# Forgetting attention: its output projection as seven products, and the last head sums between two halves of the values' projection

**Trace summary.** How to read it: one execution, slowest core, us unless ns; L and a number is a source line. 1 busy time by engine, 2 the same in 40 slices (tenths; PEclk the granted TensorE clock), 3 DMA queues, 4 the chain that set the end, 5 groups by cost and what they waited for, 6 DMA issues and landing times.

```text
span 3104.9 us, 42252 instructions
## 1 busy us (share of the span) xinstructions
PE 3003.0 (97%) x18102; PEld 2554.3 (82%) x18102; DVE 1768.4 (57%) x2317; ACT 649.4 (21%) x1184; POOL 412.3 (13%) x390
## 2 busy tenths in 40 slices
PE   6989999999899999989989999999999999999998
PEld 5878888888678888878778878888888777888887
DVE  4646645455454653531566668887556134877754
ACT  1311100021341110002336531221010164111201
POOL 2112210120001220020013301111120011111101
PEclk9999999999999999999999999999999999999999
DMA  4222231322102222212100022223222100222320
GB/s 120 68 66 83 82 109 55 96 69 68 41 14 83 94 82 77 87 56 69 61 1 4 4 91 82 82 82 102 75 82 82 55 1 19 68 92 94 102 75 28
DMA packets 207574, 209.50 MB, mean 67 GB/s; under 512 B 8996, under 2 KB 206332, under 8 KB 207388
## 3 DMA queue, kind: packets, MB, share of 16 engines
q1 hardware_dynamic: 207356, 206.76, 20.9%
q10 hardware_dynamic: 32, 0.03, 0.0%
HBM read 204.65 MB, written 2.10 MB: 67 GB/s over the span
## 4 chain that ended last, share of the span: by engine, by line
PE 91%; DVE 5%; ACT 2%; issue 1%; POOL 1%; SPq 1%; DMA 0%; POOLq 0%; DVEq 0%; ACTq 0%
PE pp L252 55%; PE pp L149 16%; PE pp L1179 4%; PE pp L2626 2%; PE pp L2606 1%; PE pp L1915 1%; PE pp L1284 1%; PE pp L1898 1%; PE pp L1574 1%; PE pp L1870 1%; PE pp L2655 1%; PE pp L1307 1%; PE pp L2278 1%; DVE arena L328 1%; DVE arena L1015 1%
## 5 line engine op out<-in xcount | busy, mean ns | idle before, releaser
L252 PE MATMUL pp<-arena 128*128 128x264 f32 (+1 forms) x8176 | 1800.6, 383 | 5.9 <-DVE arena L309 4.1
L252 PEld LDWEIGHTS pp<-arena 128*128 128x128 f32 x8176 | 1550.3, 190 | 254.8 <-DVE arena L309 5.5
L149 PE MATMUL pp<-arena 128*128 128x256 f32 (+5 forms) x2400 | 536.4, 384 | 10.7 <-DVE arena L1025 8.0
L149 PEld LDWEIGHTS pp<-arena 128*128 128x128 f32 (+4 forms) x2400 | 447.2, 187 | 96.0 <-issue 15.6
L810 POOL TENSOR_TENSOR sq<-sq 128x512 f32<-128x512 f32 (+1 forms) x48 | 80.6, 1680 | 741.9 <-ACT sq L790 739.0
L340 ACT COPY arena<-pp 128x528 f32<-128x528 f32 (+1 forms) x58 | 33.6, 580 | 584.4 <-PE pp L252 539.4
L328 DVE TENSOR_TENSOR arena<-arena 128x256 f32<-128x256 f32 (+4 forms) x172 | 145.6, 869 | 6.0 <-POOL arena L2507 2.4
L2433 ACT ACTIVATE arena<-arena,par 128x528 f32<-128x528 f32 x88 | 68.1, 821 | 385.8 <-DVE arena L2464 385.8
L2507 POOL TENSOR_TENSOR arena<-arena 128x528 f32<-128x528 f32 x44 | 72.1, 1638 | 494.5 <-DVE arena L2476 494.5
L1149 POOL TENSOR_TENSOR arena<-arena 128x1024 f32<-128x1024 f32 x32 | 83.4, 2607 | 324.8 <-ACT arena L1097 281.6
L1179 PE MATMUL pp<-arena 128*128 128x256 f32 (+1 forms) x576 | 125.7, 380 | 0.0
(11 more groups left out here) (290 smaller groups left out, 2830.1 us busy)
## 6 DMA issues: line engine op xcount, KB each, us to landing
arena<-in_mlp_w_dram SPq DMA_DIRECT2D x64, 1024.0 KB, 5.5
arena<-in_ffn_up_dram SPq DMA_DIRECT2D x44, 1024.0 KB, 5.1
arena<-in_ffn_down_dram SPq DMA_DIRECT2D x16, 1408.0 KB, 8.0
arena<-in_fox_w_in_dram SPq DMA_DIRECT2D x12, 1024.0 KB, 5.5
arena<-in_lru_w_in_dram SPq DMA_DIRECT2D x8, 1024.0 KB, 7.0
arena<-in_lru_w_out_dram SPq DMA_DIRECT2D x4, 1024.0 KB, 5.2
arena<-in_fox_w_out_dram SPq DMA_DIRECT2D x4, 1024.0 KB, 5.3
arena<-in_rw_wk_dram SPq DMA_DIRECT2D x4, 1024.0 KB, 7.6
```

Source lines behind the costliest of these rows:

```text
L149: mm = pe.matmul(bank[0:m, h, 0:r.shape[1]], slot[0:kp, kk, j * P:j * P + m], r, start=kt == 0, stop=kt == nk - 1)
L252: return pe.matmul(k.pp[seventh(k, name, n, i) % NB][:, j, 0:hw], stationary[i][:, kk, j * P:(j + 1) * P], moving[i][:, kk, :], start=kk = ...
```

**Starting point.**

- time, median of 3 runs: 3106.22 us (3105.04 to 3106.98)
- the profiled execution's own time: 3106.63 us
- span of its profile: 3104.9 us
- TensorE matmul (PE) busy: 3003.0 us, 97% of the span
- VectorE (DVE) busy: 1768.4 us, 57%
- ScalarE (ACT) busy: 649.4 us, 21%
- GpSimd (POOL) busy: 412.3 us, 13%
- mean granted TensorE clock: 0.99
- share of TensorE in the chain that ended last: 91%
- HBM read: 204.65 MB, 67 GB/s over the span

**Computes.**

```python
def fox_mixer(h, w_in, b_f, q_gain, k_gain, w_out):
    u = h @ w_in
    q, k, v, f_logit = jnp.split(u, [D_MODEL, 2 * D_MODEL, 3 * D_MODEL], axis=-1)
    q = rms_norm(heads(q), q_gain)
    k = rms_norm(heads(k), k_gain)
    v = heads(v)
    log_f = jax.nn.log_sigmoid((f_logit + b_f).astype(jnp.float32))
    c = jnp.cumsum(log_f, axis=1).transpose(0, 2, 1)
    ...
        s = s + cb[..., :, None] - c[:, :, None, :]
        s = jnp.where(k_pos[None, :] <= q_pos[:, None], s, NEG_INF)
        p = jax.nn.softmax(s, axis=-1)
        return jnp.einsum('bhqk,bhkd->bhqd', p.astype(v.dtype), v)
    ...
    return o @ w_out

# in first_block, for each layer
        x = x + mixed
        x = x + sq_relu_mlp(rms_norm(x, mlp_norm[layer]), mlp_w1[layer], mlp_w2[layer])
```

**Patch.** The values' projection is split in two stages of 512 columns, `fox_va` and `fox_vb`, and the product that sums the squares of the last key group stands between them, in the order of every engine (TensorE, ScalarE's root, VectorE's reciprocals and scalings). The output projection is planned as two pairs of column blocks with seven half-size products each; its weight sums and input sums are made by VectorE once all head outputs have been copied, its results are combined into `x` by VectorE, and the following norm gets its tiles two at a time. The semaphores that count weight sums and input sums are shared by all stages, with a base for each stage (`Steps`); in the other stages the diff changes nothing but that.

```diff
@@ -189,6 +189,26 @@
 ONE, TWO, SEVEN, SIX, FOUR, FIVE, THREE = range(7)
 
 
+class Steps:
+
+
+    def __init__(self, sem, base):
+        self.sem, self.base = sem, base
+
+    def wait(self, eng, n):
+        eng.wait_ge(self.sem, self.base + n)
+
+
+def weight_steps(k, groups):
+    k.n_weight_sums += 4 * groups
+    return Steps(k.weight_summed, k.n_weight_sums - 4 * groups)
+
+
+def input_steps(k, n):
+    k.n_input_sums += n
+    return Steps(k.input_summed, k.n_input_sums - n)
+
+
 def plan_seven(k, name, src, pairs, row0=0, nk=None, s1_apart=True):
 
 
...
@@ -256,9 +276,9 @@
             if i in (ONE, TWO):
                 block_landed(pe, k, name, n, i)
             if i == SEVEN:
-                pe.wait_ge(summed, 4 * n + 1)
+                summed.wait(pe, 4 * n + 1)
             if i == SIX:
-                pe.wait_ge(summed, 4 * n + 4)
+                summed.wait(pe, 4 * n + 4)
             take(pe, k, seventh(k, name, n, i))
 
         todo = [ONE, TWO, SEVEN, SIX, FOUR, FIVE, THREE]
...
@@ -1217,10 +1239,12 @@
             k.psum.add(f"fox_sum{u - 1}", ["act"] * 2)
     k.psum.add("fox_roots", ["dve"])
     rspans = [(t * P, (t + 1) * P) for t in range(4)]
-    plan_tokens(k, "fox_v", w_in, (2 * D, 3 * D), spans, ["act", "dve"])
+    plan_tokens(k, "fox_va", w_in, (2 * D, 2 * D + D // 2), spans, ["act", "dve"])
     k.psum.add(f"fox_sum{NG - 1}", ["act"] * 2)
+    plan_tokens(k, "fox_vb", w_in, (2 * D + D // 2, 3 * D), spans, ["act", "dve"])
     last_tile = len(k.psum.readers)
-    plan_product(k, "fox_out", w_out, [(0, D)], "dve")
+    plan_seven(k, "fox_out", w_out, [(2 * n * GW + GW, 2 * n * GW) for n in range(2)])
+    KH = KT // 2
 
     NC = 10 * P
     at = 0
...
@@ -1246,7 +1270,11 @@
              (5, ((2, 2), (2, 3)), 1024, 1280))
     put = {0: 0, 1: 512, 3: 896, 2: 1024}
     at_p = {i: c0 for i, bank, b0, c0 in blocks}
-    start_early = k.psum.base["fox_out"] % NB != 3
+    start_early = k.psum.base["fox_out"] % NB < 2
+    T = [k.ring[:, 0:KH, KT + i, 0:hw] for i in range(3)]
+    So = [k.work(i * KH * GW, KH, GW) for i in range(3)]
+    to, uo = (k.work(3 * KH * GW + i * 2 * hw, 2, hw) for i in range(2))
+    osum_s, oin_s = weight_steps(k, 2), input_steps(k, 4)
 
     def pe(e):
         product(e, k, "fox_f", h_tile(k, t0), h_wait(e, k, hb))
...
@@ -1266,8 +1294,9 @@
             if u:
                 sums(u - 1)
         turn_roots(e, k, "fox_roots", rspans)
-        product_tokens(e, k, "fox_v", lambda kt, a, b: k.h[:, kt, 1 + a:1 + b], lambda kt: None)
+        product_tokens(e, k, "fox_va", lambda kt, a, b: k.h[:, kt, 1 + a:1 + b], lambda kt: None)
         sums(NG - 1)
+        product_tokens(e, k, "fox_vb", lambda kt, a, b: k.h[:, kt, 1 + a:1 + b], lambda kt: None)
 
 
         for g in range(last_tile - NB, last_tile):
...
@@ -1316,8 +1345,13 @@
                 turn(n - 2)
             if n >= 4 and n % 2 == 0:
                 values((n - 4) // 2)
-        product(e, k, "fox_out", lambda kt, h: o[:, kt, h * hw:(h + 1) * hw],
-                lambda kt: e.wait_ge(o_s, kt + 1 if start_early else KT))
+        def ready_out(i, kk):
+            if i in (ONE, TWO):
+                e.wait_ge(o_s, 2 * kk + i + 1 if start_early else KT)
+            elif i in NEEDS:
+                oin_s.wait(e, NEEDS[i])
+
+        product_seven(e, k, "fox_out", o, So, T, hw, ready_out, osum_s)
 
     def act(e):
         was_read(e, k, k.psum.base["fox_f"])
...
@@ -1356,8 +1390,9 @@
             if u:
                 roots(u - 1)
         was_read(e, k, k.psum.base["fox_roots"])
-        read_tokens(k, "fox_v", e, "act", v, k.small[:, 50:55])
+        read_tokens(k, "fox_va", e, "act", v, k.small[:, 50:55])
         roots(NG - 1)
+        read_tokens(k, "fox_vb", e, "act", v[:, :, D // 2:D], k.small[:, 50:55])
 
         def exps(n):
             for j, (i, bank, b0, c0) in enumerate(blocks):
...
@@ -1381,6 +1416,9 @@
                 exps(n)
             if 0 <= n - 2 < HEADS:
                 copies(n - 2)
+        e.wait_ge(o_s, KT)
+        for n in range(2):
+            keep_first(e, k, "fox_out", n, to, hw)
 
     def dve(e):
 
...
@@ -1409,7 +1447,7 @@
             if u == NG - 1:
                 keep_roots(e, k, "fox_roots", rspans)
                 was_read(e, k, k.psum.base["fox_roots"])
-                read_tokens(k, "fox_v", e, "dve", v, k.small[:, 50:55])
+                read_tokens(k, "fox_va", e, "dve", v, k.small[:, 50:55])
             for j in range(2):
                 t, g = 2 * u + j, k.psum.base[f"fox_sum{u}"] + j
                 was_read(e, k, g)
...
@@ -1426,6 +1464,8 @@
                         e.scalar_tensor_tensor(kT[rows, t - KT, p, :], raw[rows, t % 4, :], pcol(k, "fox_k_gain")[rows, :],
                                                rsq[rows, t % 3, 0:SEQ], ALU.mult, ALU.mult).then_inc(qk_s, 1)
 
+        read_tokens(k, "fox_vb", e, "dve", v[:, :, D // 2:D], k.small[:, 50:55])
+
         def maxima(n):
             for j, (i, bank, b0, c0) in enumerate(blocks):
                 e.wait_ge(s_full, 3 * n + bank + 1)
...
@@ -1453,7 +1493,18 @@
                 scale(n - 1)
             if n >= 5 and n % 2:
                 outs((n - 5) // 2)
-        add(e)
+        e.wait_ge(o_s, KT)
+        weight_sums(e, k, "fox_out", 0, So, osum_s, "a21")
+        input_sums(e, o, T, 0, KH, hw, oin_s, 0, (0, 1))
+        weight_sums(e, k, "fox_out", 0, So, osum_s, "s2")
+        weight_sums(e, k, "fox_out", 0, So, osum_s, 1)
+        input_sums(e, o, T, 0, KH, hw, oin_s, 0, (2, 3))
+        for n in range(2):
+            before, add = residual_adds(k, "fox_out", n, t0, hw)
+            combine(e, k, "fox_out", n, to, uo, hw, add, before,
+                    middle=(lambda e: weight_sums(e, k, "fox_out", 1, So, osum_s, 0)) if n == 0 else None)
+            if n == 0:
+                weight_sums(e, k, "fox_out", 1, So, osum_s, 1)
 
     def pool(e):
         for g in x_before:
...
@@ -1469,7 +1520,7 @@
         e.wait_ge(zero, 5)
 
     x_before = list(k.x_before)
-    add = residual(k, "fox_out", t0)
+    plan_pairs(k, "fox_out", False)
     return Stage(pe, act, dve, pool)
 
 
```

More of the change, by code:

```diff
@@ L295, in weight_sums @@
             block_landed(dve, k, name, n, b)
-        dve.tensor_tensor(a21, a11, a21, ALU.subtract).then_inc(summed, 1)
+        dve.tensor_tensor(a21, a11, a21, ALU.subtract).then_inc(summed.sem, 1)
     if part in (0, "s2"):
@@ L299, in weight_sums @@
             filled(dve, k, seventh(k, name, n - 1, SIX))
-        dve.wait_ge(summed, N + 1)
-        dve.tensor_tensor(s2, a22, a21, ALU.subtract).then_inc(summed, 1)
+        summed.wait(dve, N + 1)
+        dve.tensor_tensor(s2, a22, a21, ALU.subtract).then_inc(summed.sem, 1)
     if part == 1:
@@ L304, in weight_sums @@
             filled(dve, k, seventh(k, name, n - 1, THREE))
-        dve.wait_ge(summed, N + 2)
-        dve.tensor_tensor(s4, a12, s2, ALU.subtract).then_inc(summed, 1)
+        summed.wait(dve, N + 2)
+        dve.tensor_tensor(s4, a12, s2, ALU.subtract).then_inc(summed.sem, 1)
         if s1 is None:
             filled(dve, k, seventh(k, name, n, ONE))
-        dve.tensor_tensor(a11 if s1 is None else s1, s2, a11, ALU.add).then_inc(summed, 1)
+        dve.tensor_tensor(a11 if s1 is None else s1, s2, a11, ALU.add).then_inc(summed.sem, 1)
 def in_place(X, T, a, b, hw):
@@ L324, in input_sums @@
         if i:
-            dve.wait_ge(parts, done + min(i, 2))
+            parts.wait(dve, done + min(i, 2))
         o, x, y, op = ((t3, b22, b12, ALU.subtract), (t2, t3, b11, ALU.add), (t4, t2, b21, ALU.subtract),
                        (t1, b22, t2, ALU.subtract))[i]
-        dve.tensor_tensor(o, x, y, op).then_inc(parts, 1)
+        dve.tensor_tensor(o, x, y, op).then_inc(parts.sem, 1)
 NEEDS = {SEVEN: 1, SIX: 2, FOUR: 3, FIVE: 4}
@@ L449, in build @@
         k.x_written = sem("x_written")
+        k.weight_summed = sem("weights_summed")
+        k.input_summed = sem("inputs_summed")
         stages = plan(k)
@@ L1058, in stage_mlp @@
     hid_a, hid_b = hid[:, 0:NF // 2, :], hid[:, NF // 2:NF, :]
-    up_s, down_s, tu_s, td_s, made, squared, relu = (k.sem(f"mlp{l}_" + n) for n in (
-        "up_weight_sums", "down_weight_sums", "up_input_sums", "down_input_sums", "up_ready", "squared", "relu_ready"))
-    down_sb = k.sem(f"mlp{l}_down_b_weight_sums")
+    made, squared, relu = (k.sem(f"mlp{l}_" + n) for n in ("up_ready", "squared", "relu_ready"))
+    up_s, down_s, down_sb = weight_steps(k, NU), weight_steps(k, 2), weight_steps(k, 2)
+    tu_s, td_s = input_steps(k, 4 * KU), input_steps(k, 4 * KD + 4)
     sum_pairs(k, hb, X, Tu, hw, tu_s)
@@ L1069, in ready @@
             elif i in NEEDS:
-                e.wait_ge(tu_s, 4 * kk + NEEDS[i])
+                tu_s.wait(e, 4 * kk + NEEDS[i])
         def ready_a(i, kk):
@@ L1075, in ready_a @@
             elif i in NEEDS:
-                e.wait_ge(td_s, 4 * kk + NEEDS[i])
+                td_s.wait(e, 4 * kk + NEEDS[i])
         def ready_b(i, kk):
```

(25 more changed lines are left out.)

**After the run.** New time over old: 0.997, so close to no change.

| | median | all runs | ratio to before, 95% interval |
|---|---|---|---|
| before, the same chip | 3106.02 us (8 runs) | 3103.04 to 3107.11 | |
| after | 3097.76 us (8 runs) | 3093.26 to 3099.06 | 0.997 (0.9961 to 0.9979) |

The kernel became 8.3 us faster (the interval says 6.5 to 12.1 us), where 15.2 us were forecast; the time lies above the range given. The profiled execution of after took 3099.01 us, its span is 3096.8 us; of before 3106.63 and 3104.9 us.

What follows compares the result with a forecast made beforehand. TensorE was taken to bound the kernel nearly everywhere. 10.1 us ahead of the scores plus 5.1 us in the output projection (6.9 - 1.1 - 0.7) gave 15.2 us, from 3106.2 to 3091.0 us, range 3087.5 to 3095.5 us.

Steps and rivals of the forecast that it cites:

- the gap ahead of the scores: Before the first attention scores: TensorE's 10.01 us idle time shrinks to VectorE's 0.88 us read; 10.1 us gained with faster first scores.
- the slow start: First scores behind the idle time, 2.04 us where the same pair took 1.13 one head later: about 1 us gained.
- VectorE's eight sums at the start of the output projection: Ahead of the first combine: 1.22 us each, 9.8 us, hidden beneath the first three products; TensorE should not wait.
- At the change of pairs the weight sums come late ... I estimate 1.1 us: In the output projection: TensorE waits 1.1 us for weight sums, from 2.07 us in the later projection with 528 tokens.
- the 5.1 forecast for this part: Output projection with seven products: 6.9 us saved on rows, less 1.1 at the change of pairs and 0.7 at the border.
- the border to the MLP: Output projection to MLP: two tiles finish after the last product; VectorE's reciprocal and square end about 0.7 us late.
- The stages behind are bound by TensorE and merely move forward: Everything after the changed stretches: bound by TensorE, only starting earlier; no gain or loss of its own in the sum.
- The rival for a slower kernel: Output projection: 9.8 us of sums stand open, combining holds TensorE another 10 us; about 3113 us; chance of slower 0.02.

**Why the prediction was wrong.**

**The main cause of the measured outcome.** The gain comes from the first part of the change, the last head sums moved between the halves of the values' projection, which closed a gap of 10 us ahead of the scores. With that part alone the kernel took 3096.02 us against 3107.30 us before (ratio 0.996, 0.9945 to 0.9975); with the seven products alone it took 3105.77 us, which the interval does not tell from before (0.9995, 0.9985 to 1.0004). In the profiles the first part gives 10.20 us and the second 0.95 us.

**Right: the gap ahead of the scores, forecast at 10.1 us, measured 10.20 us.** TensorE's idle time there fell from 10.01 to 1.28 us, 8.73 us where 9.1 were forecast, and the attention behind it became 1.47 us shorter where about 1 us was forecast for the slow start; that the two errors cancel is luck. Behind the 10 us gap the granted clock had been 0.50, the lower of its two levels, and after the change it was 1.00.

**Right: VectorE's eight sums at the start of the output projection, ahead of its first combining of results, cost nothing.** From the first to the end of the last they take some 9.4 us, and TensorE ran 160 rows in 34.77 us without a break.

**The step that failed: "At the change of pairs the weight sums come late ... I estimate 1.1 us".** The change of pairs is the place where the output projection passes from the first pair of column blocks to the second; ahead of the second pair's fourth product TensorE waits for VectorE's weight sums. The price was 4.24 us, in two pieces:

- The wait itself was 2.29 us. The forecast had taken 1.1 us, from a wait of 2.07 us in a later output projection that has seven products already (`rw_o`, in the recurrent layer), shortened because there are 512 tokens here instead of 528. The rows do not support the shortening: with fewer tokens TensorE's 160 rows took 1.10 us less (34.77 after 35.87 us), VectorE's work up to the last weight sum only 0.88 us less, and the wait grew. Both waits hold a stretch that could be taken away. While GpSimd added squares for the next norm, four input sums of VectorE took 3.88 us instead of 1.68, and one weight sum 2.28 instead of 1.22. With GpSimd's adds held back until the weight sums were made, the same sums took 1.69 and 1.22 us and the wait was gone. The Trainium skill, "SBUF — State Buffer", section "Who interferes with whom", says that a VectorE instruction with two SBUF inputs contends with a GpSimd instruction that reads SBUF, and one with a single SBUF input outside the 2-port modes does not. The rows agree: the sums have two inputs in SBUF, and an add with one of its two inputs in PSUM kept its 0.69 us beside GpSimd.
- Around the end of the wait the granted clock was 0.91 and then 0.67 over 4 us each, and 96 rows (matmul instructions) took 22.68 us instead of some 20.7: 1.95 us. No term of the forecast had this. With VectorE's two last weight sums moved ahead of the scalings and input sums, the wait went, the clock stayed at 1.00, and the stretch from the output projection to the MLP's end took 438.87 us instead of 443.11. That kernel took 3090.11 us against 3107.30 us of before, and its projection with the border gave 5.19 us. That this is near the 5.1 forecast for this part is chance: it was made up of a wait of 1.1 and a border of 0.7 us, where this kernel has no wait and a border of 1.7.

**Mis-sized: the border to the MLP, forecast at 0.7 us for VectorE's reciprocal and square.** The seven products save 32 rows of 0.217 us, 6.94 us; less 4.24 and the 0.95 that were left over, the border cost 1.75 us. The trace has it as 0.40 us ahead of the MLP's third product and 0.33 us ahead of the fourth, both waits for weight sums, and 0.99 us ahead of the fifth, a wait for VectorE's first read behind reciprocal and square. The forecast had counted only the last of these (and called that product the fourth).

**Failed: "The stages behind are bound by TensorE and merely move forward".** They moved, but with no fixed length. From the MLP's end to the end of the span the same kernel took 1755.24 us in one profile and 1751.79 us in another; before it was 1751.86 us. The profiles put 11.15 us on the stretches that the change touches; the first comparison gave 8.3 us and the second 11.2 (3106.77 to 3095.54 us, ratio 0.9964, 0.9952 to 0.9977). Both intervals hold 11.15 us, and a spread of 3.45 us behind the change is enough for the difference.

The spread of 3.45 us between the two profiles of the changed kernel can be placed in the main. 2.43 us lie in the recurrent layer ahead of `rw_o`, 1.65 of them at its end, where over 8 us the granted clock was 0.57 and 0.57 in the one profile and 0.57 and 1.00 in the other, with the same instructions; 0.89 us lie between the MLP behind that layer and the output projection of stick-breaking attention (`sb_out`), again with more time at a lower clock in the first. Only 0.10 us lie in `rw_o`, where the clock fell in both. Against the kernel before, the first profile lost 2.04 us in `rw_o`: 0.35 us because the wait there was 2.42 us after 2.07, which it is, to 0.01 us, in all five profiles with seven products in the attention's projection and the old order in `rw_o`, and 1.69 us because the 48 rows behind the wait took 12.65 us after 10.96. Over all profiled kernels these rows took 12.5 to 12.7 us in some and 10.96 us in others, both there and in `sb_out`, and with the order turned in all three output projections the slow rows were gone everywhere (3086.02 us). The Trainium skill, "TensorE: Matmul & The Clock Gate", section "What's actually happening", calls the number of slow matmuls at a kernel's start run-variable, since the gate's watch is not tied to that start; the rows agree in kind: with the same wait of 2.42 us the 48 rows took 10.96 us in one kernel and 12.65 in another. Why the clock falls in one execution and holds in the next stays open.

**The rival for a slower kernel** (VectorE's 9.8 us of sums stand open ahead of the products and its combining costs another 10 us, about 3113 us; its own terms, 3106.2 - 10.1 - 6.9 + 9.8 + 10, give 3109.0) did not happen: its first half, the sums at the start, is hidden entirely, and of its second half 6 of the 10 us came about (4.24 at the change of pairs and 1.7 at the border), less than the 6.9 us saved on rows.

**What to carry to other kernels.**

A scheme that trades matmuls for elementwise sums is worth what its sums leave hidden: look at which sum the next product waits for, and put that sum ahead of work that nobody waits for yet; here this order was worth 4.2 us where the whole scheme gave 0.95. A wait is the difference of two engines' work: whoever carries it over to another size rescales both, and here the wait grew when the work shrank. Price a wait of the busiest engine together with the clock behind it, and read from the rows whether VectorE's durations in the sum were taken beside GpSimd. And look first for gaps of TensorE of many microseconds that another independent product can cover: moving two small products (8 rows) gave 10.2 us.

**What the runs showed of the hardware that had not been expected.**

- A wait of 2.1 to 2.4 us between two stretches in which TensorE was fully busy was enough for the granted clock to fall towards its lower level (1.2 GHz) in some executions: in 3 of 3 at `fox_out` (2.29 us), in 4 of 7 at `rw_o` (2.07 to 2.43 us) and in 4 of 7 at `sb_out` (2.08 us). The first 48 rows then took 1.6 to 2.0 us more. In the five places where the wait had been removed it did not fall once.
- A clock that held at one place could fall at the next. In the last stage all eight profiles have the same wait of TensorE, 3.04 or 3.05 us. In the four in which the 48 rows at `sb_out` had been slow, the clock held behind it and the stage took 28.23 to 28.26 us from the last MLP's end; in the other four it fell to 0.50 and the stage took 29.77 to 29.92 us. So removing the slow rows at `sb_out` (about 1.7 us) went with a loss of about 1.5 us here. That the one causes the other is not shown.
- GpSimd's adds of 128x512 stretched VectorE's instructions beside them: input sums of 128x256 from 0.42 to 0.97 us each, a weight sum of 128x1024 from 1.22 to 2.28 us. With the order turned it was the two scalings (`tensor_scalar`) that ran beside them, at 2.90 us instead of 0.88, and nobody waited for these. The rows of that kernel's timeline:

```profile
920.23 0.88 DVE L801 TENSOR_SCALAR arena<-x,par 128x512 f32<-128x512 f32 x2
...
927.26 1.22 DVE L326 TENSOR_TENSOR arena<-arena 128x1024 f32<-128x1024 f32 x1
...
928.39 1.22 DVE L329 TENSOR_TENSOR arena<-arena 128x1024 f32<-128x1024 f32 x1
929.21 4.35 POOL L832 TENSOR_TENSOR sq<-sq 128x512 f32<-128x512 f32 x3 [34.56 <-ACT sq L812]
929.53 2.90 DVE L801 TENSOR_SCALAR arena<-x,par 128x512 f32<-128x512 f32 x2
```

The weight sums (L326, L329) at 927.26 and 928.39 us are done, nearly all of it before GpSimd starts at 929.21 us; the scalings (L801) pay, and the four input sums behind them, which took 2.63 us.
- The stretch from the output projection to the MLP's end came out within 0.01 us in kernels of the same order (443.11 three times, 438.86 to 438.87 three times), although the whole kernel's time spread over 1.5 to 6 us from run to run. A stretch between two landmarks of the trace resolved the cause where the medians could not.
